# Mixture of experts: one branch per stage on the number of rounds, in place of a branch in each quad

### What does this kernel compute?

```python
def hier_moe(h, w_rg, b_rg, w_re, b_re, w_gate, w_up, w_down, ws_gate, ws_up, ws_down, w_sg):
    """Top-1 group, then top-2 experts inside the group; plus gated shared expert."""
...
    top_v, top_i = lax.top_k(el_sel, TOP_K)
    gate = jax.nn.softmax(top_v, axis=-1) * p_sel[:, None]
    eid = g_sel[:, None] * EXPERTS_PER_GROUP + top_i
...
    def expert_block(args):
        xb, e = args
        hid = jax.nn.silu(xb @ w_gate[e]) * (xb @ w_up[e])
        return hid @ w_down[e]
...
    y = jnp.zeros((N, D), xt.dtype).at[tok_sorted].add(out[dest] * gate_sorted[:, None])
    ys = (jax.nn.silu(xt @ ws_gate) * (xt @ ws_up)) @ ws_down
    y = y + jax.nn.sigmoid(xt @ w_sg) * ys
    return y.reshape(B, T, D)
```

### What does the change do?

On TensorE, ScalarE and VectorE the quads of a stage become a function `quads(many)` that is emitted twice: under a branch for `rounds > 1`, with the loop over further rounds in every quad and no branch around it, and under a branch for `rounds < 2`, where a quad is one round with no inner loop or branch and its number is `q + before`. On VectorE the copies of the gates and ranks move into `rounds_of`. The work of a round, the loads and SyncE's program are the same.

```diff
--- before.py
+++ after.py
@@ -1699,21 +1699,35 @@
                         return qq * 32 + (16 * (parity + 1) + (16 * filled0[s] if s < SLOTS else 16 * QUADS * l))
                     return landed
 
-                for q in range(2 * PEELED):
-                    landed = landed_by(q // 2, q % 2)
-                    with pe.If(rounds > 1):
-                        with pe.Fori(1, rounds) as r:
-                            one_round((rounds * q + before if q else before) + r - 1, q % 2, landed, first=q == 0)
-                    one_round(rounds * (q + 1) + before - 1, q % 2, landed, True, first=q == 0, second=(0, 1, None, None)[q],
-                              turn=(0, None, 1, None)[q], meanwhile=[(), (), [(0, 0), (0, 1)], [(1, 0), (1, 1)]][q])
-                with pe.Fori(PEELED, QUADS // 2) as qq:
-                    for parity in range(2):
-                        landed = landed_by(qq, parity)
-                        q = qq * 2 + parity
-                        with pe.If(rounds > 1):
+                def quads(many):
+
+                    def opens(q):
+                        return before if isinstance(q, int) and q == 0 else (q * rounds if many else q) + before
+
+                    def closes(q):
+                        return opens(q) + rounds - 1 if many else opens(q)
+
+                    def further(q, parity, landed, first=False):
+                        if many:
                             with pe.Fori(1, rounds) as r:
-                                one_round(q * rounds + before + r - 1, parity, landed)
-                        one_round(q * rounds + before + rounds - 1, parity, landed, True)
+                                one_round(opens(q) + r - 1, parity, landed, first=first)
+
+                    for q in range(2 * PEELED):
+                        landed = landed_by(q // 2, q % 2)
+                        further(q, q % 2, landed, first=q == 0)
+                        one_round(closes(q), q % 2, landed, True, first=q == 0, second=(0, 1, None, None)[q],
+                                  turn=(0, None, 1, None)[q], meanwhile=[(), (), [(0, 0), (0, 1)], [(1, 0), (1, 1)]][q])
+                    with pe.Fori(PEELED, QUADS // 2) as qq:
+                        for parity in range(2):
+                            landed = landed_by(qq, parity)
+                            q = qq * 2 + parity
+                            further(q, parity, landed)
+                            one_round(closes(q), parity, landed, True)
+
+                with pe.If(rounds > 1):
+                    quads(True)
+                with pe.If(rounds < 2):
+                    quads(False)
                 n.x += 2
                 n.pos = 0
                 for s in range(SLOTS):
@@ -2317,16 +2331,30 @@
                     act.wait_ge(S("quad_down"), c + 1)
                     nc.scalar.copy(z_slots[:, 0:512], ps[:, 6, :]).then_inc(S("z_lo"), 1)
 
-                for q in range(3):
-                    with act.If(rounds > 1):
-                        with act.Fori(1, rounds) as r:
-                            one_round((rounds * q + before if q else before) + r - 1)
-                    one_round(rounds * (q + 1) + before - 1, second=(0, 1, None)[q], turn=(0, None, 1)[q])
-                with act.Fori(3, QUADS) as q:
-                    with act.If(rounds > 1):
-                        with act.Fori(1, rounds) as r:
-                            one_round(q * rounds + before + r - 1)
-                    one_round(q * rounds + before + rounds - 1)
+                def quads(many):
+
+                    def opens(q):
+                        return before if isinstance(q, int) and q == 0 else (q * rounds if many else q) + before
+
+                    def closes(q):
+                        return opens(q) + rounds - 1 if many else opens(q)
+
+                    def further(q):
+                        if many:
+                            with act.Fori(1, rounds) as r:
+                                one_round(opens(q) + r - 1)
+
+                    for q in range(3):
+                        further(q)
+                        one_round(closes(q), second=(0, 1, None)[q], turn=(0, None, 1)[q])
+                    with act.Fori(3, QUADS) as q:
+                        further(q)
+                        one_round(closes(q))
+
+                with act.If(rounds > 1):
+                    quads(True)
+                with act.If(rounds < 2):
+                    quads(False)
 
             def experts_sums(l):
                 return lambda i: act.wait_ge(sem(f"tile_{i}_scattered"), QUADS * (l + 1))
@@ -3215,25 +3243,36 @@
                     dve.wait_ge(S("quad_down"), c + 1)
                     V.tensor_copy(z_slots[:, 512:D], ps[:, 5, :]).then_inc(S("z_hi"), 1)
 
-                def rounds_of(q, second=None):
-                    dve.wait_ge(S("ranks_picked"), q * 3 + (3 * QUADS * l + 2))
-                    V.tensor_copy(r_rank_x, r_rank).then_inc(S("ranks_picked"), 1)
-                    if second == 0:
-                        dve.wait_ge(sem("gate_sig"), gates_seen)
-                        shared_hidden(0, 1)
-                    with dve.If(rounds > 1):
-                        with dve.Fori(1, rounds) as r:
-                            one_round((q * rounds + before if second != 0 else before) + r - 1, r_rank_x, q)
-                    one_round((q * rounds + before if second != 0 else before) + rounds - 1, r_rank, q, second=second)
-
-                for q in range(2):
-                    V.tensor_copy(r_gate, moe_gates[:, :, q * QUAD:(q + 1) * QUAD]).then_inc(S("ranks_picked"), 1)
-                    V.tensor_copy(r_rank, rank[:, :, q * QUAD:(q + 1) * QUAD]).then_inc(S("ranks_picked"), 1)
-                    rounds_of(q, second=q)
-                with dve.Fori(2, QUADS) as q:
-                    V.tensor_copy(r_gate, moe_gates[:, :, bass.ds(q * QUAD, QUAD)]).then_inc(S("ranks_picked"), 1)
-                    V.tensor_copy(r_rank, rank[:, :, bass.ds(q * QUAD, QUAD)]).then_inc(S("ranks_picked"), 1)
-                    rounds_of(q)
+                def quads(many):
+
+                    def opens(q):
+                        return before if isinstance(q, int) and q == 0 else (q * rounds if many else q) + before
+
+                    def closes(q):
+                        return opens(q) + rounds - 1 if many else opens(q)
+
+                    def rounds_of(q, at, second=None):
+                        V.tensor_copy(r_gate, moe_gates[:, :, at]).then_inc(S("ranks_picked"), 1)
+                        V.tensor_copy(r_rank, rank[:, :, at]).then_inc(S("ranks_picked"), 1)
+                        dve.wait_ge(S("ranks_picked"), q * 3 + (3 * QUADS * l + 2))
+                        V.tensor_copy(r_rank_x, r_rank).then_inc(S("ranks_picked"), 1)
+                        if second == 0:
+                            dve.wait_ge(sem("gate_sig"), gates_seen)
+                            shared_hidden(0, 1)
+                        if many:
+                            with dve.Fori(1, rounds) as r:
+                                one_round(opens(q) + r - 1, r_rank_x, q)
+                        one_round(closes(q), r_rank, q, second=second)
+
+                    for q in range(2):
+                        rounds_of(q, slice(q * QUAD, (q + 1) * QUAD), second=q)
+                    with dve.Fori(2, QUADS) as q:
+                        rounds_of(q, bass.ds(q * QUAD, QUAD))
+
+                with dve.If(rounds > 1):
+                    quads(True)
+                with dve.If(rounds < 2):
+                    quads(False)
 
             def first_of(mask, w):
```

### Where does the old version spend its time?

The page is one execution under the profiler, slowest core; times in us unless marked ns, Lnnn a source line. Parts: engine busy times, 40 slices in busy tenths (PEclk is TensorE's granted clock), DMA queues, the critical chain, the costliest instruction groups (busy, mean ns, idle before and its releaser), DMA issues.

```text
span 2762.0 us, 35562 instructions
## 1 busy us (share of the span) xinstructions
PE 2396.5 (87%) x14300; PEld 1467.1 (53%) x14300; DVE 1167.6 (42%) x2266; ACT 481.0 (17%) x970; POOL 203.5 (7%) x265
## 2 busy tenths in 40 slices
PE   6999998899999998999899877767799998877776
PEld 4455556478568544686585432333486944323333
DVE  3146635567767755676324111111367551111111
ACT  1033224211011013210102000000223420000001
POOL 3112101110000110100100000000100010000000
PEclk8999999899999999999999998999899989988898
DMA  7568669355545532454745999999833069999997
GB/s 267 205 240 300 214 215 375 99 197 177 205 153 182 193 100 92 160 182 172 263 143 215 420 412 416 421 421 421 316 123 111 1 256 403 396 413 421 421 421 317
DMA packets 265470, 722.43 MB, mean 262 GB/s; under 512 B 15312, under 2 KB 149104, under 8 KB 211952
## 3 DMA queue, kind: packets, MB, share of 16 engines
q1 hardware_dynamic: 252352, 692.10, 65.9%
q0 software_dynamic: 12976, 28.31, 3.0%
HBM read 719.17 MB, written 1.18 MB: 261 GB/s over the span
## 4 chain that ended last, share of the span: by engine, by line
PE 67%; DMA 20%; DVE 7%; ACT 2%; SPq 2%; issue 2%; DVEq 0%; ACTq 0%
PE ps L1045 13%; DMA ring<-in_moe_w_up 12%; PE ps L962 9%; PE ps L1651 7%; PE ps L1132 7%; PE ps L987 6%; DMA ring<-in_moe_w_down 5%; PE ps L1229 4%; PE ps L1211 3%; PE ps L1183 2%; PE ps L1771 2%; DMA ring<-in_ada_w 2%; PE ps L1680 2%; SPq L601 2%; PE ps L998 1%
## 5 line engine op out<-in xcount | busy, mean ns | idle before, releaser
L1651 PE MATMUL ps<-arena 128*32 128x512 f32 x1536 | 252.0, 647 | 72.1 <-DMA ring<-in_moe_w_up 65.8
L962 PE MATMUL ps<-ring,hT 128*128 128x512 f32 x576 | 259.0, 606 | 15.8 <-ACT hT L1898 11.8
L1651 PE MATMUL ps<-ring,arena 128*32 128x512 f32 x512 | 251.4, 649 | 0.0
L1639 PE MATMUL ps<-arena,hT 128*128 128x128 f32 x1024 | 150.5, 316 | 71.4 <-DMA arena<-in_moe_w_gate 58.1
L1639 PEld LDWEIGHTS ps<-arena,hT 128*128 128x128 f32 x1024 | 145.1, 229 | 96.2 <-issue 95.4
L1651 PEld LDWEIGHTS ps<-arena 128*32 128x32 f32 x1536 | 68.8, 116 | 230.0 <-issue 178.8
L962 PEld LDWEIGHTS ps<-ring,hT 128*128 128x128 f32 x576 | 109.6, 194 | 148.4 <-issue 130.5
L987 PE MATMUL ps<-hT,ring 128*128 128x256 f32 x768 | 172.6, 387 | 2.5 <-ACT hT L1898 1.5
L987 PEld LDWEIGHTS ps<-hT,ring 128*128 128x128 f32 x768 | 148.5, 194 | 24.4 <-ACT hT L1898 2.3
L1680 PE MATMUL ps<-ring,arena 128*32 128x512 f32 x1024 | 131.1, 657 | 24.1 <-ACT arena L2314 15.4
L3210 DVE TENSOR_TENSOR arena<-ps,arena 128x256 f32<-128x256 f32 x32 | 13.6, 424 | 316.4 <-ACT arena L2308 316.4
(11 more groups left out here) (563 smaller groups left out, 3521.5 us busy)
## 6 DMA issues: line engine op xcount, KB each, us to landing
ring<-in_moe_w_down SPq DMA_DIRECT2D x128, 1024.0 KB, 16.1
ring<-in_ada_w SPq DMA_DIRECT2D x48, 2048.0 KB, 12.5
arena<-in_moe_w_gate SPq DMA_DIRECT2D x96, 1024.0 KB, 12.0
arena<-in_moe_w_up SPq DMA_DIRECT2D x96, 1024.0 KB, 10.2
ring<-in_ffn_w_in SPq DMA_DIRECT2D x66, 1024.0 KB, 7.8
ring<-in_ffn_w_out SPq DMA_DIRECT2D x33, 1024.0 KB, 4.9
ring<-in_moe_w_gate SPq DMA_DIRECT2D x32, 1024.0 KB, 15.9
ring<-in_moe_w_up SPq DMA_DIRECT2D x32, 1024.0 KB, 18.0
```

The costliest lines, as they stand in the source:

```text
L962: m = pe.matmul(o3, lhsT_of(k), ring[:, a:a + 2, k * EH:(k + 1) * EH], start=start and k == 0, stop=stop and k == KC - 1)
L1639: m = pe.matmul(ps[:, 6 + k // 4, (k % 4) * P:(k % 4 + 1) * P], h_routed[t][:, k, :], sel[:, t, :], start=t == 0, stop=t == 1)
L1651: m = pe.matmul(ps[a * CAP:(a + 1) * CAP, 5, :].rearrange("p (u c) -> p u c", u=2), x_slots[:, k, a * CAP:(a + 1) * CAP], slot_pair(gate_s ...
```

### What were the times without the change?

| | |
|---|---|
| time, median of 3 | 2768.1 us |
| profiled execution, own time | 2763.86 us |
| its span | 2762.0 us |
| TensorE busy | 2396.5 us (87%) |
| VectorE busy | 1167.6 us (42%) |
| ScalarE busy | 481.0 us (17%) |
| memory read | 719.17 MB |
| mean granted TensorE clock | 0.951 |
| quads of the first expert stage (line 1651 from) | 1504.4 us |
| quads of both stages end (last scatter) | about 1971 and 2752 us |

### What was expected?

The prediction took the quads where the change acts as bound by weight reads, with DMA at 419 GB/s. Of 8.3 us of gaps about 4.4 us come out: 2768.1 - 4.4 = 2763.7 us, between 2758 and 2769.5.

### Faster or slower?

About level: a run takes 0.26% more time than it did.

The changed kernel takes 2772.01 us (median of 20 runs, 2764.85 to 2782.48), the kernel before 2765.56 us (median of 20, 2759.22 to 2778.28). The ratio is 1.0026, 95% interval [1.0014, 1.0038]: slower by 0.26%, where 0.16% faster was forecast. The profiled execution has a span of 2769.3 us. A quad is a group of four experts; a gap is time in which TensorE's products (PE in the lines) stood still and the profile shows nothing that they waited for.

What follows compares the result with a forecast made beforehand.

Steps and rivals of the forecast that it cites:

- The loop quads are bound by weight reads: Second layer's stage: TensorE waits for up weights in 13 quads, DMA moves 419 GB/s; a TensorE gap there costs nothing.
- The gaps of 2.6 to 3.0 us ahead of early quads: Between one quad's scatter and the next's gather: 2.75 us first layer, 2.59 and 3.00 us second, 8.3 us removed.
- Of 8.3 us of gaps, 4.4 us come out: Early quads: DMA holes behind late slot releases lose 2.0, 1.6 and 0.8 us; the rest becomes longer weight waits.
- The long jump replaces the first quad's jump and is free: Start of each stage: jump over the several-round program counted as free, as the first gather follows with TensorE supplied with work.
- The other side: Stage starts: gaps are code fetch after any jump; unhidden longer jump adds about 3 us per layer, 2774 us; slower: 0.08.

### Why was the prediction wrong?

The main cause of the loss is TensorE's one long jump at the start of each expert stage, over the program for several rounds, which the prediction counted as free. It takes 3.4 to 6.5 us in the traces and stands ahead of the first gather, on the path to the first release of weight slots (the buffers that the next weights are loaded into). With this jump in front, the time from the last shared product to that release was 12.2 to 20.1 us, mean 16.5 over six stage starts; in the ten starts without it, it was 12.1 to 12.4. That is 4.3 us per stage, 8.6 us per run. The jump is TensorE's alone: with only TensorE changed the ratio to the kernel before was 1.0051 [1.0032, 1.0069], with only ScalarE and VectorE changed 1.0004 [0.9989, 1.0020]. Putting the single-round program first, with nothing else changed, moves the jump to the stage's end: 2765.2 us instead of 2772.8 on the same chip, the time of the kernel before (2764.6 us, ratio 1.0002 [0.9988, 1.0017]).

Point by point (a quad is four experts; the first four quads of a layer are written out, the other twelve are a loop):

1. *The loop quads are bound by weight reads, and a TensorE gap in them costs nothing.* The first half holds: TensorE waits for up weights in 12 or 13 quads of the second layer in the traces with its branches in each quad and in 14 or 15 in those without, and DMA moved 410 to 416 GB/s over that stage in all eight. The second half wasn't tested, since the branches there took only 0.2 to 0.4 us behind the loop's first quad.

2. *The gaps of 2.6 to 3.0 us ahead of early quads are the branches and go away.* Right: their branch records took 5.7 to 6.0 us, of which a scatter of 3.7 us hid part, and without them the gaps are gone. But there are four and not three, 10.8 us in place of 8.3: one of 2.46 us ahead of quad 1 of the first layer was overlooked. Nor is a gap the whole of it: in the trace of the kernel before the gather behind each of the four took 5.5 us, at a granted clock of 0.69 or 0.70, and 3.7 us in the kernels without these branches. Only two branches of a layer are slow; the others took 0.2 to 0.4 us.

3. *Of 8.3 us of gaps, 4.4 us come out, by the holes in DMA.* The holes did close: 397, 362 and 374 GB/s became 420, 422 and 421. The rest of the two stages, after the first release, was 926.1 us in the mean of three traces with TensorE's branches in each quad (923.1 to 929.7) and 922.9 us in the mean of five without (920.5 to 925.8). That is 3.2 us less, in traces whose ranges overlap. The timed pairs don't settle it: the kernel with no branch at all has a ratio of 0.9987 [0.9970, 1.0005], 3.6 us faster by its middle, but that with the single-round program first 1.0002 [0.9988, 1.0017], no faster. So the mechanism is seen in the rates of DMA, and that it gives time back isn't shown.

4. *The long jump replaces the first quad's jump and is free, since TensorE has work queued.* This is the step that failed. The first quad's short jump took 0.36 to 0.39 us before. The long one took 3.4 to 6.5 us in the six stage starts with it. It began with 2.1 to 2.3 us of products queued in four of them, where it left gaps of 3.2 to 4.7 us, and with 3.8 and 3.9 us in two, where it took 3.5 and 3.4 us and was hidden. In these two the queued products ran at a granted clock of 0.63 and 0.75, so that a lower clock, and not the plan, helped to hide it. I took the missing gap in the kernel before as a sign that the queue hid a slow jump there; it was a fast jump. The trace had the durations of the branch records, and I read only the gaps.

5. *The other side: a jump of about 3 us per layer that isn't hidden, 2774 us.* I named it and gave it 0.08. Its jump came true, with a gap that isn't 3 us in each layer but none or 3.2 to 4.7 us. Unforeseen was what it costs beyond the gap: TensorE's granted clock was 0.70 to 0.72 in the gather behind three of the four gaps and 0.50 and 0.64 in the two halves of the fourth, and these gathers took 5.2 to 6.5 us instead of 3.6 to 3.8. It also said that nothing else would be removed: the early gaps did go, and whether that gave time back is open.

The sum with the measured terms: 8.6 us for the long jumps, less 3.2 us for the closed holes, is 5.4 us; timed were 2772.0 - 2765.6 = 6.4 us, with an interval of the ratio that spans 3.9 to 10.5 us. The 8.6 us are the mean of three traces, one of them of the kernel with TensorE alone changed; the two of the changed kernel itself give 7.1 us, less 3.8 us for the rest, 3.3 us. So the direction of the loss and its main cause are shown, and its split only roughly. For the kernel with TensorE alone changed, whose trace has both jumps in full (36.2 us of starts against 24.4) and a rest of 925.8 us, the same sum gives 11.8 - 0.3 = 11.5 us, and 13.0 us were timed (8.8 to 19.1 by the interval).

Rivals. Larger code that slows untouched parts: the 7.2 us ahead of the first stage in the first pair of traces weren't there in the second trace of the changed kernel (1499.9 us against 1499.8), and the same code in the other order timed as the kernel before. But the kernel without the second program is 2.9 us under that one in the median, with overlapping intervals, and a cost of code size of that amount, which would offset the closed holes, stays possible. ScalarE and VectorE: their branches took 0.04 to 0.07 us, and no cost of their part is seen. More fetched code: the two instruction queues moved 134 packets after and 142 before, so it isn't the amount that costs.

The Trainium skill, "Runtime: NRT & Kernel Launch", section "Instruction fetch mechanics", says that prefetch is sequential and that a taken branch whose target lies outside the buffered window has to wait for a DMA fetch of the target. The traces agree in the jump over a whole program (3.4 to 6.5 us against 0.08 us for the branch that falls through). That the engine was fetching in this time is read from the rule: no run here shows the fetch, nor which targets lay outside the window. The Trainium skill, "Advanced Engine Details and Errata", section "Control Flow Timing", gives about 108 ns for a compare and branch. Here TensorE's fall-through took 83 ns, most of its short jumps 208 to 441 ns and the long one 3.4 to 6.5 us.

Open is why the two slow short jumps of a layer stand where they do (the same quads in both traces of before), and why a long jump takes 3.4 us in one run and 6.5 us in another.

### What carries over to other kernels?

Put the path that is taken in practice first, behind the branch that falls through, and let the rare program lie behind it, so that the long jump comes where nothing waits for the engine. That took the time from 2772.8 to 2765.2 us here. Price a branch by its own record, not by its count: here 14 of TensorE's 16 branches in a layer took 0.2 to 0.4 us and two took some 6 us each. And ask of a stall how much queued work lies in front of it and what stands behind: here four slow branches per run, each with a gap behind it, cost too little to show in a timed pair, while a stall ahead of the first release of the weight slots did.

### What did the runs show of the hardware?

- A TensorE compare and branch took 0.08 us falling through, 0.2 to 0.4 us for most short jumps, 5.7 to 6.2 us for two short jumps per layer (1.3 us for one of these once), and 3.4 to 6.5 us for a long one.
- The gather behind a gap of 2.5 to 4.7 us took 5.2 to 6.5 us instead of 3.7 in 13 of 15 cases, at a granted clock of about 0.7, with 0.50 in one first half; in the other two it took 3.8 us, at 1.00.
- The same long jump varied by 3 us between two runs of the same kernel. With that and with 2.1 to 3.9 us of queued products to hide it, its cost at one stage start was anything from 0 to 7.9 us.
- The start of the first expert stage came at 1495.2 to 1507.0 us in eight traces, although the code ahead of it is the same in all: 12 us of scatter in single traces, more than the whole effect.
